# Last attention of a two-block transformer: scores, maxima and exponentials by token block, values between the turns, six modulation pairs beside the output product

### Which function is being tuned?

```python
def attn_mixer(h_lat, h_ctx, ...):            # 16 query heads, 4 key heads, head 64
    q, k, v = ...                             # 256 queries; 512 keys: context, then tokens
    s = jnp.einsum('bqhgd,bkhd->bhgqk', q_blk, k_all)
    p = jax.nn.softmax(s, axis=-1)
    o = jnp.einsum('bhgqk,bkhd->bqhgd', p, v_all)
    y_lat = o @ w_o

# layer 1 of the second block
sh1, sc1, g1, sh2, sc2, g2 = adaln_2(c, w_mod[1], b_mod[1])   # silu(c) @ w_mod + b_mod, six chunks
x = x + g1 * attn_mixer(...)
x = x + g2 * hier_moe(modulate(x, norm2_g[1], sh2, sc2), ...)
```

### What does the change do?

- Scores: a bank is claimed and signalled for one head and one token block, instead of two banks for one head.
- Maxima, negated maxima and exponentials go token block by token block over the two heads of a pair; the copy of the first turned head stands between the two blocks of exponentials, and a normalisation ahead of each block of maxima.
- The values of an earlier pair stand between the two turns of a step instead of behind both.
- Six modulation pairs move from the steps of the attention to the first three output products, two in each; the last two accumulators are then summed over the partitions and made into columns at WO+3 (before: rows at WO, columns at WO+1).

```diff
@@ -288,8 +288,11 @@
                            (QKV + 2, QKV + 4, 2), (QKV + 3, QKV + 5, 2), (QKV + 4, WO, 1), (QKV + 5, WO + 1, 1)):
         order.append((step, ("w", u)))
         order += [(step, item) for item in islice(last, pairs)]
-    order += [(ATT + 2 * i, item) for i, item in enumerate(last)]
-    order += [(WO, ("w", WO + 2)), (WO + 1, ("w", WO + 3))]
+    order += [(WO, item) for item in islice(last, 2)]
+    order += [(WO, ("w", WO + 2))]
+    order += [(WO + 1, item) for item in islice(last, 2)]
+    order += [(WO + 1, ("w", WO + 3))]
+    order += [(WO + 2, item) for item in last]
     for slot in range(SLOTS[1]):
         order += [(MOE1, ("g", 1, slot)), (MOE1, ("u", 1, slot))]
     return order
@@ -350,7 +353,7 @@
                 waiting.append(key)
                 if len(waiting) < 2 and key not in ((0, 2), (0, 5)):
                     continue
-                done = WO - 1 if step >= MOE0 else min(step + (3 if step % LAYER < 9 else 2), POOL_UNIT)
+                done = WO + 3 if step >= WO else WO - 1 if step >= MOE0 else min(step + (3 if step % LAYER < 9 else 2), POOL_UNIT)
                 done = done if step >= 0 else -1
                 while done not in (-1, POOL_UNIT) and (
                         self.rows[done] or done < POOL_UNIT and 8 <= done % LAYER <= 16):
@@ -367,7 +370,7 @@
     @staticmethod
     def at_once(step):
 
-        return step in (-1, POOL_UNIT) or step < POOL_UNIT and step % LAYER == 24
+        return step in (-1, POOL_UNIT, WO + 3) or step < POOL_UNIT and step % LAYER == 24
 
 
 def build(nc, a, out):
@@ -1452,22 +1455,18 @@
 
             for k in range(10):
                 if k < 8:
-                    for h in (2 * k, 2 * k + 1):
-                        claim(2 * (h % 2))
-                        claim(2 * (h % 2) + 1)
-                        e.wait_ge(*pooled.at("q2", h // 4))
-                        e.wait_ge(*copied.at("kd2", h // 8, h // 4 % 2))
                     for qt in range(2):
                         for h in (2 * k, 2 * k + 1):
                             q, keys, _, _ = head2(h)
-                            b = 2 * (h % 2)
-                            d = mm(psum[:, b + qt, :], q[:, qt * P:(qt + 1) * P], keys, True, True)
-                            if qt:
-                                d.then_inc(*scored.on(2, h))
-                                freed[b] = freed[b + 1] = [(expd, (2, h, 1))]
+                            b = 2 * (h % 2) + qt
+                            claim(b)
+                            e.wait_ge(*pooled.at("q2", h // 4))
+                            e.wait_ge(*copied.at("kd2", h // 8, h // 4 % 2))
+                            mm(psum[:, b, :], q[:, qt * P:(qt + 1) * P], keys, True, True).then_inc(
+                                *scored.on(2, h, qt))
+                            freed[b] = [(expd, (2, h, qt))]
                 if 1 <= k <= 8:
                     turn_p2(2 * k - 2)
-                    turn_p2(2 * k - 1)
                 if k >= 2:
                     pair = k - 2
                     b = 6 + pair % 2
@@ -1483,6 +1482,8 @@
                             if kt == 3:
                                 d.then_inc(*weighed.on(2, h))
                     freed[b] = [(rest, ("o", 2, pair))]
+                if 1 <= k <= 8:
+                    turn_p2(2 * k - 1)
             stage = ("e", 1)
             close(WO - 1)
             for j in range(4):
@@ -1493,6 +1494,7 @@
                     sum_pair(stage, 2 * j - 2, j == 1, S)
             idle(4, 2)
             sum_pair(stage, 6, False, S)
+            close_norm(WO + 3)
             norm(stage)
             moe(1)
 
@@ -1947,23 +1949,27 @@
                 e.activation(att_room[:, 4 + h % 4, :], psum[:, 4:6, :].rearrange("p b c -> p (b c)"), ACT.Copy).then_inc(
                     *copied.on("pt", 2, h))
 
+            def weights2(k, qt):
+                for h in (2 * k, 2 * k + 1):
+                    st, scale = stats[:, h, :], head2(h)[2]
+                    e.wait_ge(*stat.at("neg", 2, h, qt))
+                    if h >= 4:
+                        e.wait_ge(*turned.at("p", 2, h - 4))
+                    e.activation(att_room[:, h % 4, qt * S2:(qt + 1) * S2], psum[:, 2 * (h % 2) + qt, :], ACT.Exp,
+                                 bias=st[:, 2 + qt:3 + qt], scale=scale[:, qt:qt + 1],
+                                 accum_out=st[:, 4 + qt:5 + qt]).then_inc(*expd.on(2, h, qt))
+
             for k in range(10):
+                if k < 8:
+                    weights2(k, 0)
                 if 1 <= k <= 8:
                     turned2(2 * k - 2)
                 if k < 8:
-                    for h in (2 * k, 2 * k + 1):
-                        st, scale = stats[:, h, :], head2(h)[2]
-                        e.wait_ge(*stat.at("neg", 2, h))
-                        if h >= 4:
-                            e.wait_ge(*turned.at("p", 2, h - 4))
-                        for qt in range(2):
-                            e.activation(att_room[:, h % 4, qt * S2:(qt + 1) * S2], psum[:, 2 * (h % 2) + qt, :], ACT.Exp,
-                                         bias=st[:, 2 + qt:3 + qt], scale=scale[:, qt:qt + 1],
-                                         accum_out=st[:, 4 + qt:5 + qt]).then_inc(*expd.on(2, h, qt))
+                    weights2(k, 1)
+                if k >= 2:
+                    pair_hi(2, k - 2)
                 if 1 <= k <= 8:
                     turned2(2 * k - 1)
-                if k >= 2:
-                    pair_hi(2, k - 2)
             for j in range(4):
                 feed(WO + j)
                 if j == 2:
@@ -1976,6 +1982,7 @@
                     square(("e", 1), 2 * j - 1, S)
             square(("e", 1), 6, S)
             square(("e", 1), 7, S)
+            mod_rows_out(WO + 3)
             norm_root(("e", 1))
             moe(1)
 
@@ -2596,18 +2603,21 @@
             queries2(2)
             queries2(3)
             for k in range(11):
-                if 1 <= k <= 8:
-                    for h in (2 * k - 2, 2 * k - 1):
-                        normalise(2, h)
-                if k < 8:
-                    for h in (2 * k, 2 * k + 1):
-                        st, b = stats[:, h, :], 2 * (h % 2)
-                        e.wait_ge(*scored.at(2, h))
-                        e.tensor_reduce(st[:, 0:2], psum[:, b:b + 2, :], AX.X, ALU.max).then_inc(*stat.on("max", 2, h))
-                        e.wait_ge(*stat.at("max", 2, h))
-                        e.wait_ge(*stat.at("rstd2", h // 4))
-                        e.scalar_tensor_tensor(out=st[:, 2:4], in0=st[:, 0:2], scalar=-1.0, in1=head2(h)[2], op0=ALU.mult,
-                                               op1=ALU.mult).then_inc(*stat.on("neg", 2, h))
+                for qt in range(2):
+                    if 1 <= k <= 8:
+                        normalise(2, 2 * k - 2 + qt)
+                    if k < 8:
+                        for h in (2 * k, 2 * k + 1):
+                            e.wait_ge(*scored.at(2, h, qt))
+                            e.tensor_reduce(stats[:, h, qt:qt + 1], psum[:, 2 * (h % 2) + qt, :], AX.X, ALU.max).then_inc(
+                                *stat.on("max", 2, h, qt))
+                        for h in (2 * k, 2 * k + 1):
+                            st = stats[:, h, :]
+                            e.wait_ge(*stat.at("max", 2, h, qt))
+                            e.wait_ge(*stat.at("rstd2", h // 4))
+                            e.scalar_tensor_tensor(out=st[:, 2 + qt:3 + qt], in0=st[:, qt:qt + 1], scalar=-1.0,
+                                                   in1=head2(h)[2][:, qt:qt + 1], op0=ALU.mult, op1=ALU.mult).then_inc(
+                                *stat.on("neg", 2, h, qt))
                 if k >= 3:
                     pair_lo(2, k - 3)
                 if k < 8:
```

### Where does the old version spend its time?

How to read it: one execution, slowest core, us unless ns; L and a number is a source line. 1 busy time by engine, 2 the same in 40 slices (tenths; PEclk the granted TensorE clock), 3 DMA queues, 4 the chain that set the end, 5 groups by cost and what they waited for, 6 DMA issues and landing times.

```text
span 1597.3 us, 24571 instructions
## 1 busy us (share of the span) xinstructions
PE 1507.6 (94%) x10058; PEld 1296.9 (81%) x10058; DVE 1271.4 (80%) x1829; ACT 882.3 (55%) x1220; POOL 245.7 (15%) x191
## 2 busy tenths in 40 slices
PE   6899989999999998899999899999989978989998
PEld 2889888999989987799998668888877845768887
DVE  0958898888887866699996579999958895479995
ACT  3547536445443762454543658777744455557784
POOL 3250010000005000000001410035530300310041
PEclk9999999999999999999999999999999999999999
DMA  9954497999955447678884279999964831389994
GB/s 329 289 183 133 149 327 267 324 310 336 319 185 164 152 133 239 227 271 291 288 279 172 100 257 393 393 359 370 377 245 157 316 116 72 132 304 374 370 359 158
DMA packets 184703, 408.10 MB, mean 255 GB/s; under 512 B 7608, under 2 KB 136048, under 8 KB 166032
## 3 DMA queue, kind: packets, MB, share of 16 engines
q1 hardware_dynamic: 170688, 334.53, 59.6%
q0 software_dynamic: 11264, 63.49, 10.9%
q10 hardware_dynamic: 2640, 8.52, 1.3%
HBM read 397.08 MB, written 9.45 MB: 255 GB/s over the span
## 4 chain that ended last, share of the span: by engine, by line
PE 75%; DVE 14%; ACT 5%; DMA 3%; issue 2%; POOL 1%; SPq 0%; ACTq 0%; POOLq 0%; DVEq 0%
PE psum L733 72%; DVE acc L2050 4%; DVE w_lo L2027 3%; DVE gu_lo L2061 1%; ACT att_room L1960 1%; ACT w_hi L1526 1%; DMA raw<-in_w_ada 1%; DVE tmp L2079 1%; DVE tmp L2265 1%; DVE x L2162 1%; DMA dn_raw<-in_moe_wd,over_at 1%; DVE h_lo L2088 1%; PE psum L1234 1%; DVE stats L2606 1%; PE psum L1269 1%
## 5 line engine op out<-in xcount | busy, mean ns | idle before, releaser
L2027 DVE TENSOR_TENSOR w_lo<-raw,w_hi 128x1024 fp32r<-128x1024 f32 x250 | 307.1, 1270 | 75.4 <-ACT w_hi L1526 75.2
L733 PE MATMUL psum<-h_hi,w_lo 128*128 128x256 f32 (+1 forms) x1280 | 337.7, 287 | 1.0 <-DVE w_lo L2027 1.0
L733 PE MATMUL psum<-h_lo,w_hi 128*128 128x256 f32 (+1 forms) x1280 | 338.1, 287 | 0.5 <-DVE h_lo L2282 0.5
L1526 ACT ACTIVATE w_hi<-raw 128x2048 fp32r<-128x2048 f32 x125 | 238.7, 1911 | 94.3 <-DMA raw<-in_w_up 46.2
L733 PE MATMUL psum<-h_hi,w_hi 128*128 128x256 f32 (+1 forms) x1280 | 261.7, 296 | 7.7 <-DVE tmp L2265 5.6
L733 PEld LDWEIGHTS psum<-h_hi,w_lo 128*128 128x128 f32 x1280 | 247.7, 194 | 2.5 <-DVE w_lo L2027 1.2
L733 PEld LDWEIGHTS psum<-h_lo,w_hi 128*128 128x128 f32 x1280 | 247.9, 194 | 2.0 <-DVE h_lo L2282 0.7
L2050 DVE SCALAR_TENSOR_TENSOR acc<-raw,cond,acc 128x1024 f32<-128x1024 f32 x182 | 239.9, 1326 | 4.2
L733 PEld LDWEIGHTS psum<-h_hi,w_hi 128*128 128x128 f32 x1280 | 197.4, 194 | 31.7 <-issue 18.4
L2061 DVE TENSOR_TENSOR gu_lo<-raw,gu_hi 128x2048 fp32r<-128x2048 f32 x92 | 206.6, 2287 | 14.8 <-ACT gu_hi L1543 14.8
L1543 ACT ACTIVATE gu_hi<-raw 128x2048 fp32r<-128x2048 f32 x96 | 178.4, 1907 | 0.0
(11 more groups left out here) (287 smaller groups left out, 2735.9 us busy)
## 6 DMA issues: line engine op xcount, KB each, us to landing
raw<-in_w_ada SPq DMA_DIRECT2D x48, 1024.0 KB, 6.3
raw<-in_w_mod SPq DMA_DIRECT2D x48, 1024.0 KB, 5.7
raw<-in_w_in SPq DMA_DIRECT2D x34, 1024.0 KB, 5.6
raw<-in_w_up SPq DMA_DIRECT2D x32, 1024.0 KB, 6.1
raw<-in_w_down SPq DMA_DIRECT2D x32, 1024.0 KB, 6.1
raw<-in_moe_wg SPq DMA_DIRECT2D x32, 1024.0 KB, 7.3
raw<-in_moe_wu SPq DMA_DIRECT2D x32, 1024.0 KB, 7.8
dn_raw<-in_moe_wd SPq DMA_DIRECT2D x32, 1024.0 KB, 7.3
```

Source lines behind the costliest of these rows:

```text
L733: return e.matmul(o, lhs, rhs, start=start, stop=stop, skip_group_check=True)
L1526: e.activation(flat_unit(w_hi[:, split_slot(u)]), raw[:, slot, :], ACT.Copy).then_inc(*w_rounded.on(u))
L2027: e.tensor_tensor(flat_unit(w_lo[:, split_slot(u), k]), raw[:, slot, part], plain(flat_unit(w_hi[:, split_slot(u), k])), ALU.subtract).the ...
```

### How long did it take before?

| | |
|---|---|
| median of 3 runs (lowest, highest) | 1600.67 us (1600.25, 1604.44) |
| profiled execution: its own time, its span | 1599.46 us, 1597.3 us |
| busy: PE, DVE, ACT, POOL | 94%, 80%, 55%, 15% of the span |
| last attention, 1276 to 1347 us: PE, DVE, ACT busy | 52.3, 55.0, 42.9 of 71 us, mean granted clock 0.93 |
| output products, 1347 to 1389 us: PE, DVE, ACT busy | 39.0, 14.8, 18.3 of 42 us, mean granted clock 0.96 |

### Did it help?

New time over old: 0.995, so faster.

The median fell from 1600.28 to 1592.29 us (20 runs of each on one chip): 0.995 of the time before, 95% interval 0.9938 to 0.9961, or 8.0 us. The profiled execution took 1592.92 us and spans 1591.1 us; the one before took 1599.46 us.

The account below looks back on a forecast made before the run. The prediction took a TensorE-ScalarE exchange to bound the last attention. Gains of 4, 3.5 and 1.5 us less 1 us gave 8 us, so 1592.5 us, with 1587.5 to 1598 in 8 of 10 cases.

Parts of the forecast that it names:

- What bounds the stage: Last attention: an exchange between TensorE and ScalarE, not one full engine, sets the time, 7.26 us a pair of heads.
- The sums cost little while they stand in the attention: Last attention before the change: pairs without modulation sums take the same 7.3 us, so the sums cost little there.
- The steady step: Steady pairs of the last attention: 6.6 us a pair instead of 7.26, gaining 0.66 us over six pairs, 4 us.
- The first pairs: Start of the last attention: TensorE's 4.91 us wait falls to about 2.5 us, worth 3.5 us with what follows.
- The output stage: Output products: last row sums leave for a gap, 1.5 us gained; last columns and a later first expert weight cost 1 us.
- the way to slower: Beside the output: six modulation pairs hold the ring, expert weights come late, ScalarE's squares wait, norm slips: 1606 us; slower 0.07.
- The sum: Whole kernel: gains of 4, 3.5 and 1.5 us against a cost of 1 us, 8 us in all.

### Why the forecast of 8 us came out, with two of its terms off

The main cause of the gain is that the change opens a loop between TensorE and ScalarE: that is worth 4.5 us in four steady pairs, and the first scores and exponentials in halves 3.6 us in the first three; a longer output stage takes 2.8 us back. Before, a pair of heads took 7.26 us in the last attention. ScalarE copied the first turned head and only then took the four exponentials, which free the banks for the next scores (ScalarE in the trace before):

```profile
1317.86 1.02 ACT L1947 ACTIVATE att_room<-psum 128x1024 f32<-128x1024 f32 x1 [2.01 <-PE psum L1448]
1318.78 0.77 ACT L1960 ACTIVATE att_room<-psum,stats,head_rstd 128x512 f32<-128x512 f32 x1
...
1321.04 0.79 ACT L1960 ACTIVATE att_room<-psum,stats,head_rstd 128x512 f32<-128x512 f32 x1
```

So scores (1314.81 us), first turn (1316.73), copy (1317.86), exponentials (1318.78 to 1321.83) and the next scores (1322.07) followed each other in 7.26 us. TensorE's wait of 1.11 us for the same copy lay beside this loop: its own work and that wait make 7.10 us. After the change half of the exponentials stand ahead of the copy and the values fill the wait: a pair takes 6.17 us, with 0.26 us of waiting.

In the steady steps neither half of the new order paid without the other. With the values between the turns but whole heads kept, a pair stayed at 7.26 us, the wait moving to the scores (1.34 us), and the kernel took 1.0023 of the time before; with token blocks but the values behind both turns a pair took 8.04 us or more, and the kernel 1.003. Both of these kernels also pay the longer output stage (the 2.8 us below), so the step times, and not the totals, tell what the order is worth. That both halves are needed is shown for these orders of ScalarE's work alone: whole heads with the copy behind the exponentials were not run.

The move of the six modulation pairs is the third part. It gains nothing by itself (1.0001 of the time before), but without it the new order is held at 7.62 us a pair by VectorE, busy 21.97 of 22.85 us, and the kernel reaches 0.9979 instead of 0.995.

Point by point:

- **What bounds the stage.** The forecast named the exchange of TensorE and ScalarE, not VectorE. That was right, by a narrow margin: with VectorE relieved of the sums alone, four pairs took 29.03 us against 29.20.
- **The sums cost little while they stand in the attention.** True of the old order, and incomplete. VectorE had almost no room there: its sums began 7.49 us apart (1305.29, 1312.78 and 1320.27 us) in a step of 7.26, so it fell behind, and the one later step without sums took 7.43 us and not the 7.3 that the forecast read, its exponentials held by late maxima. In the new order the sums are worth 7.62 - 6.17 = 1.45 us a pair. The forecast did not see that the order depends on their move.
- **The steady step, forecast at 6.6 us.** This term was mis-sized; it measured 6.17 us. The estimate went by ScalarE's order, but ScalarE is not what holds the step (it stands 11.7 us in all ahead of its exponentials): the second turn waits 0.26 us for the copy, and TensorE's own 5.9 us nearly fill the step. The gain of 4 us was put on six steps; it is 4.5 us in four, and the stretch from the scores of the last pair to the output gained nothing (18.58 and 18.56 us), TensorE waiting there 1.61 and 1.20 us for ScalarE's copies still.
- **The first pairs, forecast at 3.5 us.** They gained 24.50 - 20.90 = 3.6 us. The first wait fell from 4.91 to 2.53 us, as forecast; of the slow stretch behind it the second pair grew from 8.72 to 9.26 us, at a mean granted clock of 0.58 against 0.83, and the third shrank from 8.89 to 7.12. It is the token blocks that pay here: with whole heads kept and the rest of the change made, the three pairs took 25.51 us.
- **The output stage, forecast at 0.5 us in favour** (1.5 us of row sums that leave it, 1 us of columns and a later first expert weight against). This step failed: the stage became 2.8 us longer, 31.08 to 33.87 us. With no sums in the attention to free its slots, the ring of four moved almost nothing there (1 GB/s in the steady steps, 142 before), and the loads came later: the first expert weight was issued at 1351.89 us instead of 1315.40. ScalarE waits 8.39 us for output weights and 4.98 us for expert weights ahead of its squares, and TensorE then 2.09 and 1.23 us for the sums of squares. With the squares ahead of the rounding the stage took 30.05 us and the kernel 0.9915 of the time before, so the late weights in front of the squares cost 3.8 us where the forecast had them inside its 1 us. The row sums did not leave for a gap: they take 1.06 us at 1367.92 us, behind the last product and ahead of two sums of squares, and only their wait of 0.53 us is gone. So the way to slower that the forecast named was real, at about a third of what was gained.
- **The sum.** In the two traces the terms add to 3.6 + 4.5 - 2.8 = 5.3 us, where the forecast had 8; the medians are 8.0 us apart and the two profiled executions 6.5 us. Of the rest, 0.8 us lies ahead of the first scores, where both programs have the same instructions. In the traces of the seven kernels that point lies between 1273.4 and 1277.4 us, and the stretch from the scores of the last pair to the output takes 16.9 us at a granted clock of 1.00 and 18.5 to 19.1 us at lower ones. One trace a kernel does not settle the last 2 to 3 us. That the total came out so close owes something to terms off in both directions.

The maxima in halves took 684 ns each against 1219 ns for both. The Trainium skill, "VectorE: DVE Perf Modes", in its section on the TRN2 errata, gives a VectorE instruction that reads PSUM 120 cycles and one cycle an element at 0.96 GHz, which would be an estimated 658 and 1192 ns. The trace agrees within 4%. Here the cut in two cost 149 ns of VectorE a head, and with the sums moved VectorE had room for it: it was busy 20.86 of 24.68 us in the steady steps.

### What carries over to other kernels?

When two engines hand work back and forth, look for every chain that is about as long as the step: here one of 7.26 us and one of 7.10 us stood side by side, with VectorE at 7.49 us beside them, and shortening one alone gave nothing, or a loss. An engine that just keeps up with the old step has no room in a shorter one: add up its busy time against the step that is aimed at, and move its side work in the same change. Where side work goes, read what its transfers displace in the ring, and on an engine that works in order put the work that others wait for ahead of the work that waits for a load.

### What did the runs show of the hardware?

The granted clock made as much difference as some of the edits: the end of the attention took 18.6 us at 0.91 and 16.9 us at 1.00, in the old order and the new one alike. In the first pairs after the change TensorE stood idle 2.53 us, less than the 4.91 us before, and still ran the next stretch (1279.50 to 1288.76 us) at a mean granted clock of 0.58 of 2.4 GHz, so mostly at 1.2 GHz: the same scores took 4.35 us instead of 1.99. With the values behind both turns TensorE stood 2.13 us in each step, and the clock fell in some steps (0.82, 9.7 us) and not in others (1.00, 8.04 us); with the 1.11 us a step of the order before, it did not fall in four steady steps.
